# Channel sums of a conv output: four adds on VectorE ahead of one ones-matmul per statistic

## The diff under test

The bf16 copy of the conv output and one eviction per block go away, and the squares stay in f32. VectorE adds the four blocks and their squares in f32, six operations, the last two of which write bf16 sums over the place of the second block of squares. TensorE then does one matmul per statistic. In VectorE's program the adds stand behind the statistics of v and ahead of the reciprocal root.

```diff
-        cbf = sb("cbf", [128, 4, TT], BF16)
-        csq = sb("csq", [128, 4, TT], BF16)
+        csq = sb("csq", [128, 4, TT])
...
-        tmpd = [half(cbf, 0), half(cbf, 1), half(csq, 0), half(csq, 1)]
+        tmpd = [csq[:, m, :] for m in range(4)]
+        csum = csq[:, 1, :].bitcast(BF16).rearrange("p (b t) -> p b t", t=TT)
...
         def pe_stats(e, un):
-            for kind, src in [("mean", cbf), ("sq", csq)]:
+            for b, kind in enumerate(["mean", "sq"]):
                 key = (un.n, kind, 0)
                 pe_free(e, key)
-                e.wait_ge(s_ev["A"], pb.empty((un.n, "conv", 3)))
-                for m in range(4):
-                    ins = e.matmul(bank(key)[:, 0:un.T], lhsT=onesb[:], rhs=src[:, m, 0:un.T], start=(m == 0), stop=(m == 3))
-                ins.then_inc(s_grp, 1)
+                e.wait_ge(s_cadd, 6 * un.n + 5 + b)
+                e.matmul(bank(key)[:, 0:un.T], lhsT=onesb[:], rhs=csum[:, b, 0:un.T], start=True, stop=True).then_inc(s_grp, 1)
...
                 e.activation(out=cT[:, m, 0:T], in_=bank(key)[:, 0:T], func=AF.Identity, bias=cbc(l, m), scale=1.0)
-                e.activation(out=csq[:, m, 0:T], in_=bank(key)[:, 0:T], func=AF.Square, bias=cbc(l, m), scale=1.0)
-                e.activation(out=cbf[:, m, 0:T], in_=bank(key)[:, 0:T], func=AF.Identity, bias=cbc(l, m),
+                e.activation(out=csq[:, m, 0:T], in_=bank(key)[:, 0:T], func=AF.Square, bias=cbc(l, m),
                              scale=1.0).then_inc(s_ev["A"], 1)
...
+        def dve_csum(e, un):
+            n, T = un.n, un.T
+            c = lambda m: cT[:, m, 0:T]
+            q = lambda m: csq[:, m, 0:T]
+            acc = rstd_b[:, 0:T]
+            a0 = 6 * n
+            e.wait_ge(s_ev["A"], pb.empty((n, "conv", 1)))
+            e.tensor_tensor(out=acc, in0=c(0), in1=c(1), op=ALU.add).then_inc(s_cadd, 1)
+            e.tensor_tensor(out=q(0), in0=q(0), in1=q(1), op=ALU.add).then_inc(s_cadd, 1)
+            e.wait_ge(s_ev["A"], pb.empty((n, "conv", 2)))
+            e.wait_ge(s_cadd, a0 + 2)
+            e.tensor_tensor(out=acc, in0=acc, in1=c(2), op=ALU.add).then_inc(s_cadd, 1)
+            e.tensor_tensor(out=q(0), in0=q(0), in1=q(2), op=ALU.add).then_inc(s_cadd, 1)
+            e.wait_ge(s_ev["A"], pb.empty((n, "conv", 3)))
+            e.wait_ge(s_cadd, a0 + 4)
+            e.tensor_tensor(out=csum[:, 0, 0:T], in0=acc, in1=c(3), op=ALU.add).then_inc(s_cadd, 1)
+            e.tensor_tensor(out=csum[:, 1, 0:T], in0=q(0), in1=q(3), op=ALU.add).then_inc(s_cadd, 1)
...
                     dve_vbn(e, un)
+                    dve_csum(e, un)
                     dve_rstd(e, un)
                     dve_vshift(e, un)
...
                     dve_bias(e)
+                    dve_csum(e, un)
                     dve_rstd(e, un)
```

More of the change, by code:

```diff
@@ L201, in build_nc @@
         s_rs = sem("rs")
+        s_cadd = sem("cadd")
         s_cn = sem("cn")
@@ L254, in build_nc @@
         avb_f = [cT[:, l, :] for l in range(DEPTH)]
-        vbb = [csq[:, l, :] for l in range(DEPTH)]
+        vbb = [csq[:, l, 0:256].bitcast(BF16) for l in range(DEPTH)]
         junk = nt_a[:].bitcast(BF16).rearrange("p (b t) -> p b t", t=TT)
-        half = lambda t, h: t[:, 2 * h:2 * h + 2, :].rearrange("p m t -> p (m t)").bitcast(F32)
-        tmpd = [half(cbf, 0), half(cbf, 1), half(csq, 0), half(csq, 1)]
+        tmpd = [csq[:, m, :] for m in range(4)]
+        csum = csq[:, 1, :].bitcast(BF16).rearrange("p (b t) -> p b t", t=TT)
         avg_s, avb_s = xres[1][0:NS, 0:WA], xres[1][0:NS, WA:2 * WA]
```

## The program it belongs to

```python
def layer(x, conv_hist, w_in, ...):
    h = x @ w_in
    u, v, ga, bv, bg, gb = split(h, 6 blocks of 512)
    v = layer_norm(gelu(v), a_ln_g, a_ln_b)
    y_a = gelu(u) * spatial_gating(v, a_ws, a_bias) * silu(ga)
    a = bv * sigmoid(bg)
    c = depthwise_causal_conv(conv_hist, a, b_conv_w, b_conv_b)   # width 31
    y_b = silu(layer_norm(c, b_ln_g, b_ln_b)) * silu(gb)
    return layer_norm(ALPHA * x + concat(y_a, y_b) @ w_out, post_ln_g, post_ln_b)
```

## The kernel as it stood

| what | before |
|---|---|
| median of the timed runs | 2291.54 us (2289.75 to 2293.33) |
| profiled execution, its own time | 2292.39 us |
| its span, slowest core | 2290.7 us (cores 2274.3 to 2290.7) |
| busy: PE, DVE, ACT, POOL | 94%, 61%, 48%, 38% |
| chain that ended last: PE | 87% |
| mean granted TensorE clock by core | 0.971 to 0.976 |

### One profiled run, no edit

One profiled execution on the slowest core, in us unless ns is written; L12 is line 12 of the kernel. 1 busy time (PEld: TensorE's weight loads), 2 busy tenths in 40 slices (PEclk: granted clock), 3 DMA queues, 4 the chain that ended last, 5 costly groups with the idle time before them and its releaser, 6 DMA issues.

```text
span 2290.7 us, 43188 instructions; the slowest of 8 cores (2274.3 to 2290.7 us)
## 1 busy us (share of the span) xinstructions
PE 2149.5 (94%) x14512; PEld 990.3 (43%) x14512; DVE 1396.7 (61%) x2167; ACT 1092.9 (48%) x2007; POOL 873.8 (38%) x1269
## 2 busy tenths in 40 slices
PE   5799999998599999999999999999968999999995
PEld 2344444444244444444444444444433444444442
DVE  2366666677346666677576666766652666765666
ACT  1454544555244544555445455554434445555453
POOL 0234443445314443344344333432440433442344
PEclk9899999999799999999999999999978999999998
DMA  9766556545446556556997443343434344343431
GB/s 156 159 150 145 116 122 134 129 115 125 100 98 148 115 120 135 131 124 147 187 182 166 120 113 117 108 132 113 117 76 102 77 117 120 104 129 114 131 87 64
DMA packets 211976, 283.07 MB, mean 124 GB/s; under 512 B 98800, under 2 KB 164720, under 8 KB 207664
## 3 DMA queue, kind: packets, MB, share of 16 engines
q1 hardware_dynamic: 196528, 229.20, 38.6%
q0 software_dynamic: 15232, 51.12, 13.4%
HBM read 140.20 MB, written 85.54 MB: 99 GB/s over the span
## 4 chain that ended last, share of the span: by engine, by line
PE 87%; SPq 6%; DMA 2%; issue 2%; DVE 2%; ACT 1%; POOL 1%; DVEq 0%; POOLq 0%; ACTq 0%
PE pb L291 46%; PE pb L379 17%; PE pb L318 10%; PE pb L303 10%; SPq L876 5%; PE pb L329 3%; DMA Sb<-a2T 1%; PE pb L363 1%; SPq L864 1%; DMA w_bg<-wb 1%; DVE yT L572 0%; POOL yT L788 0%; DVE a2T L619 0%; DVE csq L681 0%; DVE xres L578 0%
## 5 line engine op out<-in xcount | busy, mean ns | idle before, releaser
L379 PE MATMUL pb<-w_o,yT 128*128 128x512 bf16 x2080 | 460.5, 383 | 22.6 <-DVE alast L623 12.4
L592 DVE SCALAR_TENSOR_TENSOR xres<-xres,pb 128x512 f32<-128x512 f32 (+1 forms) x260 | 173.3, 685 | 355.8 <-PE pb L379 355.8
L424 ACT ACTIVATE nt_a<-xres 128x512 bf16<-128x512 f32 (+1 forms) x260 | 162.6, 626 | 376.1 <-DVE xres L592 376.1
L379 PEld LDWEIGHTS pb<-w_o,yT 128*128 128x128 bf16 x2080 | 204.9, 99 | 272.3 <-issue 31.8
L748 POOL TENSOR_TENSOR psc<-pst 128x2 f32<-128x2 f32 x130 | 85.5, 658 | 587.7 <-ACT nt_a L424 587.6
L784 POOL TENSOR_TENSOR tT<-tT,tmpa 128x512 f32<-128x512 f32 (+1 forms) x136 | 173.8, 1305 | 338.7 <-ACT tmpa L504 338.7
L318 PE MATMUL pb<-Sb,Wst 128*32 128x512 bf16 (+1 forms) x4608 | 238.8, 364 | 46.8 <-DMA Sb<-a2T 26.7
L291 PE MATMUL pb<-xT,w_bg 128*128 128x512 bf16 (+1 forms) x1088 | 235.6, 376 | 23.9 <-DMA w_bg<-wb 20.6
L443 ACT ACTIVATE sgb<-pb 128x512 f32<-128x512 f32 (+1 forms) x136 | 77.6, 575 | 377.6 <-PE pb L291 366.8
L303 PE MATMUL pb<-w_v,xT 128*128 128x512 bf16 (+1 forms) x1040 | 235.9, 386 | 6.3 <-DMA w_v<-wb 6.3
L578 DVE SCALAR_TENSOR_TENSOR xres<-xres,psc,pg 128x1024 f32<-128x1024 f32 x130 | 167.4, 1288 | 121.2 <-POOL prs L761 119.2
(11 more groups left out here) (86 smaller groups left out, 2689.5 us busy)
## 6 DMA issues: line engine op xcount, KB each, us to landing
Sb<-a2T SPq DMA_DIRECT2D x512, 135.0 KB, 3.6
xres<-xp SPq DMA_DIRECT2D x64, 512.0 KB, 9.5
x1f<-xres SPq DMA_DIRECT2D x64, 512.0 KB, 3.3
xres<-x1f SPq DMA_DIRECT2D x64, 512.0 KB, 6.0
yp<-xres SPq DMA_DIRECT2D x64, 512.0 KB, 2.9
xT<-xpT POOLq DMA_DIRECT2D x16, 1024.0 KB, 9.7
x1b<-xres POOLq DMA_DIRECT2D x64, 256.0 KB, 5.0
w_o<-wb POOLq DMA_DIRECT2D x4, 1024.0 KB, 23.2
```

The source lines that it names most:

```text
L379: ins = e.matmul(bank(key)[:un.pt, :], lhsT=yT[:, k, 128 * j:128 * j + un.pt], rhs=W["o0" if n2 == 0 else "o1"][:, k, :], start=(k == 0), ...
L424: e.activation(out=junk[:PT, n2, :], in_=xres[j][:PT, 512 * n2:512 * n2 + 512], func=AF.Square, accum_out=pst[:PT, j, 1, n2:n2 + 1]).then_ ...
L592: e.scalar_tensor_tensor(out=xres[j][:PT, 512 * n2:512 * n2 + 512], in0=xres[j][:PT, 512 * n2:512 * n2 + 512], scalar=ALPHA, in1=bank(key) ...
```

## On the chip

The kernel now needs 8.7% more time.

| what | before | after |
|---|---|---|
| median of the timed runs | 2291.44 us | 2497.11 us |
| ratio of the undisturbed runs | 1 | 1.087, 95% interval 1.0839 to 1.0901 |
| profiled execution, its own time | 2292.39 us | 2485.0 us |
| its span, slowest core | 2290.7 us | 2483.5 us |
| mean granted TensorE clock by core | 0.971 to 0.976 | 0.932 to 0.937 |

The medians are over all runs, the ratio is over those that no slower state of a die disturbed. 1.087 x 2291.44 is 2491 us.

A forecast was written before the change was run, and what follows sets the result against it. TensorE was taken to bound the kernel. To the 2291.44 us before, the prediction added 151 us of net wait, about 4 us for the first and short units and most of 54 us for the clock: 2493 us, between 2435 and 2530.

The forecast's parts named there:

- TensorE bounds, and the six matmuls are worth 1.3 us a tile: TensorE, busy 94% of the span, sets the pace; six fewer statistics matmuls save 1.3 us a tile, 41 us over 32.
- The wait costs 4.7 us a tile net of that credit: Between v and u, TensorE waits for VectorE's adds; u starts at about 1333.7 instead of 1328.96: 151 us in all.
- The lower clock adds 1.7 us a tile: After each TensorE gap of about 5.4 us, a lower granted clock costs 1.7 us, 54 us in all, mostly counted.
- Nothing behind gives the wait back: Behind the wait, u, ga and the gating product just follow, so the 4.7 us a tile stays lost.
- the 4 us that the prediction added for the first and the two short units: Outside the 151 us for tiles, the first and the two short units were to lose about 4 us.
- The other outcome: VectorE's adds done under v's matmuls, only 41 us saved: 2250 us; faster by over 2% 0.02, within 2% 0.04.

## Review

### Why the prediction was right

The change made the kernel 8.7% slower (2291 to 2497 us, ratio 1.087) because VectorE's program puts the six adds behind the statistics of v, and TensorE, which bounds the kernel, has to wait for the adds between v and the next projection: 5.33 us of idle in 31 of the 32 whole tiles, with a lower clock behind it. That is shown by moving the adds ahead of v's statistics and changing nothing else: 2284 us, with the same work on VectorE (1514.0 us busy against 1513.2).

- **TensorE bounds, and the six matmuls are worth 1.3 us a tile.** Right. With one matmul per statistic, three of four blocks left out and no adds, a tile took 63.93 us against 65.23, that is 1.30, and the kernel 2247 us against 2291.
- **The wait costs 4.7 us a tile net of that credit.** Right. The prediction took the end of v's last statistic from the trace of before and laid the six adds behind it at the spacings of VectorE's normalisation, 0.61 us and 0.79. The adds then ran at just these: 1433.07, 1433.68, 1434.47, 1435.08, 1435.87, 1436.48. The gap was 5.33 us where 5.4 was expected. With the gap filled by 22 matmuls that nobody reads, so that the clock stayed up, a tile took 69.80 us, 4.57 above before.
- **The lower clock adds 1.7 us a tile.** Right, and u was slower in all 31 tiles with the gap, 8.1 to 9.5 us against 7.07. The term was read from a single place of the trace of before, where a 4.22 us gap was followed by a granted clock of 0.52. Filling the gap gave back 1.8 us a tile, and the kernel came down from 2497 to 2438 us although the wait was still there.
- **Nothing behind gives the wait back.** Right from tile to tile: each of the 26 distances from one whole tile to the next grew, by 6.43 us on average, to 71.66. The count was a little off: 31 tiles have the gap and not 32, and the 4 us that the prediction added for the first and the two short units do not show in the trace. 31 x 6.43 is 199 us, the profiled span grew by 192.8, and 8.7% of 2291 us is 199.
- **The other outcome needs the adds under v's matmuls.** The condition was the right one; its price of 2250 us was too good. In the kernel that meets it the time was 2284 us, since 1.1 of the 1.3 us a tile went into small delays: the mean's matmul started 0.30 us later behind v than in the kernel with one matmul per statistic and no adds, that of the squares 0.38 later behind it, and the later normalisation of v held up ScalarE's evictions of ga and with them the next bg by 0.44 us.

The predicted 2493 us lies 4 us from the median and 2 from the 2491 that the ratio gives. The price of a tile was worked out, 4.7 + 1.7 = 6.4 us against 6.43 measured; that the total came so near is in part luck, since the terms add up to 209 us, or 2500, and the prediction took some 8 us off by counting only most of the clock's part, about as much as it had too many for the tile without a gap and for the short units. VectorE's unchanged busy share, 61% before and after, tells nothing here: its position in the chain of work counted, not its load.

### What to carry to other kernels

VectorE's adds began only when the statistics ahead of them in its program were done, and 5.33 us of idle TensorE a tile came of it; ahead of them that wait was 0.5 us at most. So a helper's work for the bounding engine belongs ahead of everything that waits for that engine's latest output. Moving work from the bounding engine to one with room is worth its matmul time only if the result is there when the bounding engine comes to it; lay the new operations out on the timeline of before, from the end of the operation ahead of them. If that leaves a gap on TensorE, look up in the trace what the granted clock did after a gap of that length, and price the work behind it too.

### What the runs showed of the hardware

- The clock's part of the price could be split off: the same wait with matmuls in it cost 4.57 us a tile, and idle 6.43 on average. Matmuls without use gave back 1.8 us a tile by keeping TensorE busy.
- Six VectorE adds of 128x512 elements in f32 took 0.68 to 0.69 us each, the last two no less for writing bf16. In the same tile an f32 operation on one tensor of this size took 0.42 us (VectorE's L658, at 1440.37). The Trainium skill, "VectorE: DVE Perf Modes", Mode 2×_2P, says that f32 operations on two tensors run at the base rate, and those on one tensor from SBUF at twice that; 0.69 against 0.42 us is in line with it, at less than the full factor.
